# Position and token rows spread on TensorE, fold matrices built from the identity, in a hybrid decoder layer on eight cores

## The chip, the cores and the metric

The kernel runs on all 8 cores of one Trainium2 chip. The cores do not exchange data: each one computes 64 of the 512 positions, and the outputs are joined at the end. The metric is the device time in microseconds of the slowest core. Cores 0 to 3 lie on one die, 4 to 7 on the other.

## The reference, cut to what matters

One decoder layer with two sub-layers. The change touches three inputs of it: the rotary angles (from `positions`), the causal order of the tokens for the decay of the linear attention, and the way in which the last result is put together.

```python
def rotary(t, positions):
    inv_freq = ROPE_THETA ** (-jnp.arange(half, dtype=jnp.float32) / half)
    ang = positions.astype(jnp.float32)[..., None] * inv_freq
    cos, sin = jnp.cos(ang)[:, :, None, :], jnp.sin(ang)[:, :, None, :]
...
def reference(x, c, positions, w_ada, b_ada, w_in, ...):
    mod = jax.nn.silu(c) @ w_ada[layer] + b_ada[layer]
    sh1, sc1, g1, sh2, sc2, g2 = [m[:, None, :] for m in jnp.split(mod, 6, axis=-1)]
    u = x * (1.0 + sc1) + sh1
    y = token_mixer(u, positions, ...)        # gated linear attention and dilated attention
    x = layer_norm(DEEPNORM_ALPHA * x + (1.0 + g1) * y, ln1_g, ln1_b)
    u = x * (1.0 + sc2) + sh2
    y = conv_ffn(u, w_up, conv_w, conv_b, w_down)
    return layer_norm(DEEPNORM_ALPHA * x + (1.0 + g2) * y, ln2_g, ln2_b)
```

`x` is 512 x 2048, `w_ada` 2048 x 12288, `w_up` 2048 x 11264, `w_down` 5632 x 2048, all in f32.

## The kernel before

Every core reads all weights, some 316 MB, through a ring of blocks of 1 MB (128 partitions x 2048 f32): five slots, and eight in the feed-forward part. SP issues these loads in one fixed order and waits, before each, until the slot's last reader is done. Two kinds of block go through the ring. An "ada" block is a slice of `w_ada`: DVE multiplies it with silu(c), which stands on all partitions (`csil`), and sums it to one column of `mod` (line 859); then the slot is free. A "w" block is weights: ACT copies each half to a rounded high part (`wH`, line 594), DVE subtracts to get the low part (`wL`, line 851), then the slot is free, and PE multiplies high and low parts (`three`, three products per tile, line 1156 for all matmuls).

All engines follow one list, `PLAN`: each engine walks through the same steps and does its share of each, so a step that waits holds up what stands behind it on its engine. The first steps are `angles` and `spans`, then for k = 0 to 15 the loads of x, two ada blocks, and the modulated input `u` (DVE line 901, ACT line 597 for the high part `uH`, DVE line 906 for the low part `uL`), with PE's products of `w_first` one k behind. After that come the rest of the keys (`ka`), queries, attention, the output projection and the feed-forward part (`ua`, `ug`, `dn` blocks).

Ahead of the list stands a small prelude. SP loads the row c (8 KB) to one partition, and PE spreads it over 128 partitions by a product of a row of ones with it, four banks of 512 columns; each such f32 product shows as two passes. ACT takes silu of the four banks to `csil`. ACT's queue loads `posi` (positions) and `toks` (token numbers), both already repeated over 128 partitions on the host, 256 KB each. DVE turns positions into angles (lines 914 to 922, nine steps after the cast) and compares token numbers to `spanH` (line 927, four instructions).

The `fold` tile holds four 128x128 matrices: three put the two halves of the partitions together at the end, the fourth adds alpha times the residual. Step `rows_in` loads it on ACT's queue (line 774), and PE waits for it in step `skip`, near the end.

Of the kernel before, what the change touches and what calls it, by code (L numbers as in the profile page):

```python
# [22 lines left out]
ACT = mybir.ActivationFunctionType  # L23
F32 = mybir.dt.float32
F32R = mybir.dt.float32r
I32 = mybir.dt.int32
# [3 lines left out]
P = 128  # L30
D = 2048
T = 512
KT = D // P
TT = T // P
OWN = T // CORES
# [9 lines left out]
ALPHA = 2.0 ** 0.25  # L45
# [18 lines left out]
V_INVF, V_SGN, V_RMS, V_LNEPS, V_ONE, V_REAL = 128, 129, 130, 131, 132, 133  # L64
V_TOK, V_SPAN, V_HIST = 134, 138, 142
# [19 lines left out]
FIRST_HALF = {(what, i): h for h, (what, i, part) in reversed(list(enumerate(HALVES)))}  # L85
# [16 lines left out]
def make_plan():  # L102
# [140 lines left out]
    def at(half, *steps):  # L243
        due.setdefault(half, []).extend(steps)
# [10 lines left out]
    at(FIRST_HALF["ug", 0], ("rows_in", 0))  # L255
    for n in range(LN_PIECES):
        start = FIRST_HALF["dn", n // 2] + 4 * (n % 2)
        at(start, ("lnrow", n))
        at(start + 3, ("lnrow_e", n))
# [84 lines left out]
def build(nc, x_t, x_nat, c_in, pos_rows, w_first, w_stream, w_ada_t, w_gate, vec, tok_rows, span_win,  # L344
          win_mask, band_bias, eye, folds, ln_sel, ln_rows, gnorm_rows, out):
# [14 lines left out]
    vecs = sb("vecs", [P, NVEC], F32)  # L360
# [14 lines left out]
    def over(name, shape, dt, kb):  # L375

        return sb(name, shape, dt, at=base + int(kb * 1024) // 32 * 32)
# [8 lines left out]
    posi = over("posi", [P, T], I32, 104)  # L386
# [3 lines left out]
    toks = over("toks", [P, T], F32, 88)  # L390
# [58 lines left out]
        span_ready  # L449
# [12 lines left out]
        ln_vec ln_done ln_ready fold_in x1_step resid_in  # L462
# [54 lines left out]
    VG_BANK, VA_BANK = 4, 2  # L517
    OT_BANK, GROW_BANK = [6, 7, 0, 1], [4, 5]
# [5 lines left out]
    with nc.Block() as block:  # L524
# [46 lines left out]
        def _(act):  # L571
# [16 lines left out]
            for step, i in PLAN:  # L588
# [14 lines left out]
                elif step == "tables":  # L603
                    act.wait_ge(S["pos_step"], 10)
# [165 lines left out]
                elif step == "rows_in":  # L770
# [3 lines left out]
                    act.dma_start(fold[:], folds).then_inc(S["fold_in"], 16)  # L774
# [51 lines left out]
        def _(dve):  # L826
# [3 lines left out]
            def pos(ins):  # L830

                pos_count[0] += 1
                ins.then_inc(S["pos_step"], 1)
                dve.wait_ge(S["pos_step"], pos_count[0])
# [8 lines left out]
            V.memset(glr[:], 1.0).then_inc(S["glr_ones"], 1)  # L843
            dve.wait_ge(S["const_in"], 16)

            for step, i in PLAN:
# [56 lines left out]
                elif step == "ulow":  # L903
# [5 lines left out]
                        .then_inc(S["ul_ready"], 1)  # L909
                elif step == "angles":  # L910

                    ang, turns = tmp4[:, 2, :], tmp4[:, 3, :]
                    dve.wait_ge(S["pos_in"], 16)
                    pos(V.tensor_copy(ang, posi[:]))
                    pos(V.tensor_scalar(ang, ang, vecs[:, V_INVF:V_INVF + 1], None, ALU.mult))
# [7 lines left out]
                elif step == "spans":  # L923

                    dve.wait_ge(S["tok_in"], 16)
                    for s in range(TT):
                        V.tensor_scalar(spanH[:, s, :], toks[:], vecs[:, V_TOK + s:V_TOK + s + 1],
                                        vecs[:, V_SPAN + s:V_SPAN + s + 1], ALU.is_lt, ALU.mult)\
                            .then_inc(S["span_ready"], 1)
# [224 lines left out]
        def _(pe):  # L1154
# [9 lines left out]
            def weights(h):  # L1164
# [5 lines left out]
                if what == "first":  # L1170
# [3 lines left out]
                    if i == 0:  # L1174
                        pe.wait_ge(S["silu_c"], 1)
                    for b in range(GH + FIRST_HEADS):
                        cols = slice(b * P, (b + 1) * P)
                        three(bank(b), hi[:, cols], lo[:, cols], uH[:, i, :], uL[:, i, :], *ends)
# [87 lines left out]
            last.then_inc(S["c_spread"], 1)  # L1266

            for step, i in PLAN:
# [141 lines left out]
                elif step == "skip":  # L1410

                    if i == 0:
                        pe.wait_ge(S["fold_in"], 16)
                        pe.wait_ge(S["resid_in"], 16)
                        pe.wait_ge(S["x1_step"], 3)
                        pe.wait_ge(S["tap_step"], 16 * PAIRS)
# [40 lines left out]
def core_constants(core):  # L1457
# [26 lines left out]
    return columns, {"tok_rows": np.repeat(tok[None].astype(np.float32), P, axis=0), "span_win": span_win,  # L1484
# [119 lines left out]
```

## Time and profile before

| | us |
|---|---|
| median of 3 runs | 973.08 (970.29 to 973.67) |
| span of the profiled execution, slowest core (core 4) | 971.9 |
| spans of the eight cores | 963.6 to 971.9 |
| PE busy, core 4 | 851.3 (88%) |
| DVE busy, core 4 | 847.5 (87%) |
| ACT busy, core 4 | 578.5 (60%) |

The span runs from the first to the last instruction of a core; the time of a run is the device's own, and the profiled execution has no time of that kind recorded beside its span. Busy shares are averages over stages with different limits. The page moves 317.89 MB at a mean of 327 GB/s. Issuing a DMA is not counted as busy; "to landing" is the time from its issue to its arrival.

### The profile page before, as it was taken

What the parts mean: (1) busy time and instruction counts of PE and PEld (TensorE: products, weight loads), DVE (VectorE), ACT (ScalarE), POOL (GpSimd) and SP (SyncE); (2) the same over time, 40 slices, a digit from 0 to 9 for tenths busy, and PEclk for the clock granted to TensorE, in tenths of its full rate; (3) what the DMA queues carried; (4) which work ended last, traced back from release to release, by engine and by line L of the source; (5) the groups of instructions that cost most, each with busy time, mean ns of one, the idle gap of its engine ahead of it and who ended that gap; (6) DMA issues with size and microseconds to landing.
All of it is one profiled execution on the core that took longest, in us unless ns stands there. A gap on an engine that the chain in (4) does not pass through costs nothing.

```text
span 971.9 us, 10749 instructions; the slowest of 8 cores (963.6 to 971.9 us)
## 1 busy us (share of the span) xinstructions
PE 851.3 (88%) x3834; PEld 563.1 (58%) x3834; DVE 847.5 (87%) x1086; ACT 578.5 (60%) x828; POOL 11.4 (1%) x7
## 2 busy tenths in 40 slices
PE   2767879999798889989999789998987999989986
PEld 1545656787455457878875456555544555545553
DVE  6888888778989999988989889988989988879887
ACT  1311212544454555647776599877876877978773
POOL 0000000000000000000000000000004000000000
PEclk9988777788799999999999989999999999999999
DMA  9999999996999999999999999999999999999993
GB/s 278 328 327 334 339 335 340 339 334 214 325 346 342 329 328 335 329 347 342 335 336 341 343 332 342 343 337 337 339 342 335 342 339 346 343 332 343 344 335 107
DMA packets 46778, 317.89 MB, mean 327 GB/s; under 512 B 5283, under 2 KB 5605, under 8 KB 9856
## 3 DMA queue, kind: packets, MB, share of 16 engines
q1 hardware_dynamic: 45074, 311.32, 94.4%
q10 hardware_dynamic: 1651, 5.89, 2.0%
q8 instruction: 31, 0.51, 0.2%
q14 instruction: 22, 0.18, 0.1%
HBM read 316.40 MB, written 0.52 MB: 326 GB/s over the span
## 4 chain that ended last, share of the span: by engine, by line
DMA 45%; DVE 29%; PE 16%; ACT 5%; issue 4%; SPq 0%; DVEq 0%; ACTq 0%
DMA ring<-w_stream 25%; PE ps L1156 16%; DVE wL L851 12%; DMA ring<-w_ada_t 11%; DMA more<-w_stream 9%; DVE ring L859 7%; DVE wLmore L851 4%; ACT wH L594 3%; ACT u2f L796 1%; DVE wsum L1001 0%; DVE kA L954 0%; DVE uL L906 0%; DVE zL L1035 0%; DVE tmp L950 0%; DVE yc L1133 0%
## 5 line engine op out<-in xcount | busy, mean ns | idle before, releaser
L851 DVE TENSOR_TENSOR wL<-ring,wH 128x1024 fp32r<-128x1024 f32 (+1 forms) x230 | 269.2, 1212 | 68.9 <-ACT wH L594 68.0
L594 ACT ACTIVATE wH<-ring 128x1024 fp32r<-128x1024 f32 (+1 forms) x230 | 231.0, 1045 | 130.1 <-DMA ring<-w_stream 101.0
L859 DVE CUSTOM_DVE_ANT_0 ring<-ring,csil 128x2048 f32<-128x2048 f32 x96 | 218.2, 2286 | 13.4 <-DMA ring<-w_ada_t 12.3
L1156 PE MATMUL ps<-uH,wH 128*128 128x512 f32 x208 | 94.9, 456 | 45.3 <-DVE uL L906 24.6
L1156 PE MATMUL ps<-uH,wL 128*128 128x512 f32 x208 | 93.0, 447 | 0.0
L1156 PE MATMUL ps<-uL,wH 128*128 128x512 f32 x208 | 92.7, 446 | 0.0
L851 DVE TENSOR_TENSOR wLmore<-ring,wHmore 128x1024 fp32r<-128x1024 f32 x68 | 85.2, 1301 | 6.9 <-ACT wHmore L594 6.4
L1156 PEld LDWEIGHTS ps<-uH,wH 128*128 128x128 f32 x208 | 45.3, 218 | 64.8 <-issue 31.3
L851 DVE TENSOR_TENSOR wLmore<-more,wHmore 128x1024 fp32r<-128x1024 f32 x64 | 75.1, 1220 | 6.0 <-ACT wHmore L594 5.9
L597 ACT ACTIVATE uH<-tmp,mod 128x512 fp32r<-128x512 f32 x16 | 11.6, 723 | 114.3 <-DVE tmp L901 114.3
L1156 PE MATMUL ps<-wHmore,u2H 128*66 128x512 f32 x176 | 72.1, 409 | 6.1 <-DVE wLmore L851 6.1
L594 ACT ACTIVATE wHmore<-ring 128x1024 fp32r<-128x1024 f32 x68 | 68.7, 1058 | 11.8 <-DMA ring<-w_stream 9.9
L594 ACT ACTIVATE wHmore<-more 128x1024 fp32r<-128x1024 f32 x64 | 64.2, 1053 | 12.5 <-DMA more<-w_stream 11.6
L1156 PE MATMUL ps<-wHmore,u2L 128*66 128x512 f32 x176 | 71.5, 406 | 0.0
L1156 PE MATMUL ps<-wLmore,u2H 128*66 128x512 f32 x176 | 71.4, 406 | 0.0
L1156 PE MATMUL ps<-wH,u2H 128*66 128x512 f32 x176 | 70.0, 398 | 1.5 <-DVE wL L851 1.5
L1156 PE MATMUL ps<-wH,u2L 128*66 128x512 f32 x176 | 70.3, 399 | 0.0
L1156 PE MATMUL ps<-wL,u2H 128*66 128x512 f32 x176 | 69.8, 397 | 0.0
L1156 PE MATMUL ps<-PT,xn 128*128 128x264 f32 x256 | 61.9, 390 | 1.6 <-ACT zt L708 1.6
L1156 PEld LDWEIGHTS ps<-PT,xn 128*128 128x128 f32 x256 | 47.6, 192 | 10.3 <-ACT zt L708 1.8
L1156 PEld LDWEIGHTS ps<-uL,wH 128*128 128x128 f32 x208 | 45.0, 217 | 12.3 <-issue 1.3
L1156 PEld LDWEIGHTS ps<-uH,wL 128*128 128x128 f32 x208 | 45.4, 218 | 11.5 <-issue 1.3
(218 smaller groups left out, 1489.4 us busy)
## 6 DMA issues: line engine op xcount, KB each, us to landing
ring<-w_stream SPq DMA_DIRECT2D x140, 1024.0 KB, 15.4
ring<-w_ada_t SPq DMA_DIRECT2D x96, 1024.0 KB, 12.2
more<-w_stream SPq DMA_DIRECT2D x48, 1024.0 KB, 20.9
ring<-w_first SPq DMA_DIRECT2D x8, 912.0 KB, 13.8
xk<-x_t SPq DMA_DIRECT2D x16, 256.0 KB, 13.7
xn<-x_nat ACTq DMA_DIRECT2D x4, 1024.0 KB, 11.2
ring<-w_stream SPq DMA_DIRECT2D x2, 512.0 KB, 19.5
out<-outf SPq DMA_DIRECT2D x2, 256.0 KB, 2.1
```

The source lines that it names most:

```text
L594: A_(split_half(i)[0][:, 0:size], raw, ACT.Copy).then_inc(S["w_hi"], 1)
L597: A_(uH[:, i, :], tmp4[:, i % 2, :], ACT.Identity, bias=mod[:, SHIFT1 + i:SHIFT1 + i + 1])\
L796: A_(u2f[:, k, :], ps[:, UT_BANK[c % 2], f * Q:(f + 1) * Q], ACT.Identity, scale=lnA[:, 0, k:k + 1], bias=lnA[:, 1, k:k + 1]).then_inc(S[" ...
L851: V.tensor_tensor(lo[:, 0:size], raw, hi[:, 0:size].bitcast(F32), ALU.subtract)\
L859: V.tensor_tensor_reduce(out=slot[:], in0=slot[:], in1=csil[:], scale=1.0, scalar=0.0, op0=ALU.mult, op1=ALU.add, accum_out=mod[:, i:i + 1])\
L1156: return nc.tensor.matmul(out_, lhsT, rhs, start=first, stop=last, skip_group_check=True)
```

## The change

Positions and token numbers come from the host as one row each. PE spreads both rows over the partitions, in the way it spreads c, into banks 5 and 6, which the first weight products use later; DVE casts the row of positions first. The angles and spans read these banks instead of SBUF tiles. The load of `folds` is gone: in a new step `folds`, at the third `ua` unit, DVE clears the tile and ACT writes its blocks from the identity.

```diff
     at(FIRST_HALF["ug", 0], ("rows_in", 0))
+    at(FIRST_HALF["ua", 2], ("folds", 0))
...
-    posi = over("posi", [P, T], I32, 104)
+    posi, posf = over("posi", [1, T], I32, 104), over("posf", [1, T], F32, 106)
...
-    toks = over("toks", [P, T], F32, 88)
+    toks = over("toks", [1, T], F32, 88)
...
+    POS_BANK, TOK_BANK = 5, 6
...
                 elif step == "tables":
-                    act.wait_ge(S["pos_step"], 10)
+                    act.wait_ge(S["pos_step"], 9)
...
-                    act.dma_start(fold[:], folds).then_inc(S["fold_in"], 16)
+                elif step == "folds":
+
+                    act.wait_ge(S["fold_zero"], 1)
+                    A_(fold[:, 3, :], ident[:], ACT.Copy, scale=ALPHA).then_inc(S["fold_step"], 1)
+                    for rows in (slice(0, OWN), slice(OWN, P)):
+                        for m, to, size in ((0, 0, 1.0), (1, OWN, 1.0), (2, 0, 0.5), (2, OWN, 0.5)):
+                            A_(fold[rows, m, to:to + OWN], ident[rows, rows], ACT.Copy, scale=size)\
+                                .then_inc(S["fold_step"], 1)
...
             V.memset(glr[:], 1.0).then_inc(S["glr_ones"], 1)
+            dve.wait_ge(S["pos_in"], 16)
+            V.tensor_copy(posf[:], posi[:]).then_inc(S["row_ready"], 1)
             dve.wait_ge(S["const_in"], 16)
...
+                elif step == "folds":
+                    V.memset(fold[:], 0.0).then_inc(S["fold_zero"], 1)
                 elif step == "angles":

                     ang, turns = tmp4[:, 2, :], tmp4[:, 3, :]
-                    dve.wait_ge(S["pos_in"], 16)
-                    pos(V.tensor_copy(ang, posi[:]))
-                    pos(V.tensor_scalar(ang, ang, vecs[:, V_INVF:V_INVF + 1], None, ALU.mult))
+                    dve.wait_ge(S["rows_spread"], 2)
+                    pos(V.tensor_scalar(ang, bank(POS_BANK), vecs[:, V_INVF:V_INVF + 1], None, ALU.mult))
...
-                    dve.wait_ge(S["tok_in"], 16)
                     for s in range(TT):
-                        V.tensor_scalar(spanH[:, s, :], toks[:], vecs[:, V_TOK + s:V_TOK + s + 1],
+                        V.tensor_scalar(spanH[:, s, :], bank(TOK_BANK), vecs[:, V_TOK + s:V_TOK + s + 1],
...
                     if i == 0:
                         pe.wait_ge(S["silu_c"], 1)
+                        pe.wait_ge(S["pos_step"], 1)
+                        pe.wait_ge(S["span_ready"], TT)
...
             last.then_inc(S["c_spread"], 1)
+            pe.wait_ge(S["tok_in"], 16)
+            mm(bank(TOK_BANK), ones[0:1, :], toks[0:1, :], True, True).then_inc(S["rows_spread"], 1)
+            pe.wait_ge(S["row_ready"], 1)
+            mm(bank(POS_BANK), ones[0:1, :], posf[0:1, :], True, True).then_inc(S["rows_spread"], 1)
...
                     if i == 0:
-                        pe.wait_ge(S["fold_in"], 16)
+                        pe.wait_ge(S["fold_step"], 9)
...
-    return columns, {"tok_rows": np.repeat(tok[None].astype(np.float32), P, axis=0), "span_win": span_win,
+    return columns, {"tok_rows": tok[None].astype(np.float32), "span_win": span_win,
...
-            "pos_rows": np.ascontiguousarray(np.broadcast_to(np.asarray(positions)[0][tok], (P, T))),
+            "pos_rows": np.ascontiguousarray(np.asarray(positions)[0][tok][None]),
```

The order of DVE's instructions at the start of the program, before the change (the names in brackets are the semaphores it waits for; `ISA` on `ring` is the ada product):

```order
2 L843 MEMSET glr 17x512
3 L914 CAST tmp_81<-posi 128x512 [waits pos_in,const_in]
4 L915 TENSOR_SCALAR tmp_81<-tmp_81,vecs 128x512 [waits pos_step]
...
11 L927 TENSOR_SCALAR spanH<-toks,vecs 128x512 [waits tok_in,pos_step]
12 L927 TENSOR_SCALAR spanH<-toks,vecs 128x512 x3
13 L859 ISA ring_49,mod<-ring_49,csil 128x2048 [waits ring0_in,silu_c]
```

And with it:

```order
2 L852 MEMSET glr 17x512
3 L854 CAST posf<-posi 1x512 [waits pos_in]
4 L927 TENSOR_SCALAR tmp_81<-ps,vecs 128x512 [waits rows_spread,const_in]
...
11 L938 TENSOR_SCALAR spanH<-ps,vecs 128x512 [waits pos_step]
12 L938 TENSOR_SCALAR spanH<-ps,vecs 128x512 x3
13 L870 ISA ring_49,mod<-ring_49,csil 128x2048 [waits ring0_in,silu_c]
```

The order of the steps is the same; the first angle now waits for PE (`rows_spread`) instead of a DMA, and five instructions read `ps`.

On PE, at the same place, with the change:

```order
1 L1167 MATMUL ps<-c_row,ones 128x512 [waits ones_ready,c_in]
2 L1167 MATMUL ps<-c_row,ones 128x512 x3
3 L1167 MATMUL ps<-toks,ones 128x512 [waits tok_in]
4 L1167 MATMUL ps<-posf,ones 128x512 [waits row_ready]
5 L1167 MATMUL ps<-uH,wH_54 128x512 [waits pos_step,silu_c,span_ready,ul_ready,w_lo]
```

Rows 3 and 4 are new, and they stand behind all four products of c.

On ACT, at the third `ua` unit of the feed-forward part, with the change:

```order
430 L596 ACTIVATE wHmore_154<-more_162 128x1024 [waits w_used,ring6_in]
431 L827 ACTIVATE sgate<-yc_138 128x256 [waits tap_step]
432 L779 ACTIVATE fold<-ident 128x128 [waits fold_zero]
433 L782 ACTIVATE fold<-ident 64x64 x8
434 L596 ACTIVATE wHmore_155<-more_163 128x1024 [waits w_used,ring7_in]
```

and on DVE, at the same step:

```order
649 L862 TENSOR_TENSOR wLmore_157<-more_162,wHmore_153 128x1024 [waits w_hi]
650 L862 TENSOR_TENSOR wLmore_158<-more_162,wHmore_154 128x1024 [waits w_hi]
651 L922 MEMSET fold 128x512
652 L1158 TENSOR_TENSOR prod<-yc_137,sgate 128x256 [waits vl_ready,sil_ready]
653 L862 TENSOR_TENSOR wLmore_159<-more_163,wHmore_155 128x1024 [waits w_hi]
```

The memset and the nine copies stand between the split of one block and that of the next, ACT's wait on DVE among them; before, the two neighbours followed each other.

## Rows read from the trace of the kernel before

**Rows 1.** The page: DMA share in 40 slices; the chain by engine.

```profile
DMA  9999999996999999999999999999999999999993
DMA 45%; DVE 29%; PE 16%; ACT 5%; issue 4%; SPq 0%; DVEq 0%; ACTq 0%
```

**Rows 2.** Stretches of core 4: length, busy PE, PEld, DVE, ACT, POOL; clock, DMA, GB/s.

```profile
60.00:160.00 100.00, 79.48 (x283) 58.37 (x282) 82.10 (x102) 18.40 (x23) 0.00 (x0) 0.81 1.00 335
160.00:220.00 60.00, 59.22 (x204) 45.45 (x203) 46.33 (x44) 28.92 (x33) 0.00 (x0) 0.77 0.98 333
220.00:235.00 15.00, 15.00 (x59) 12.47 (x58) 11.04 (x14) 5.13 (x7) 0.00 (x0) 0.81 0.42 147
...
564.00:940.00 376.00, 349.17 (x1463) 202.86 (x1462) 334.56 (x437) 303.09 (x410) 11.17 (x3) 0.97 1.00 339
```

**Rows 3.** The chain in order of time, 0 to 300 us: start, us, what.

```profile
156.25 0.67 DVE uL L906
...
165.70 57.91 PE ps L1156 x200
```

**Rows 4.** Timeline of core 4, first 30 us: start, us, engine, line, what.

```profile
3.20 7.19 PE L1156 MATMUL ps<-c_row,ones 1*128 1x512 f32 x8 [3.20 <-DMA c_row<-c_in]
...
4.96 0.48 DVE L915 TENSOR_SCALAR tmp<-tmp,vecs 128x512 f32<-128x512 f32 x1
...
9.97 1.92 DVE L927 TENSOR_SCALAR spanH<-toks,vecs 128x512 f32<-128x512 f32 x4
...
12.34 2.29 DVE L859 CUSTOM_DVE_ANT_0 ring<-ring,csil 128x2048 f32<-128x2048 f32 x1 [0.45 <-ACT csil L585]
...
21.11 2.29 DVE L859 CUSTOM_DVE_ANT_0 ring<-ring,csil 128x2048 f32<-128x2048 f32 x1 [3.01 <-DMA ring<-w_ada_t]
```

**Rows 5.** Timeline of SP's queue: two issues that wait for DVE.

```profile
14.66 0.33 SPq L545 DMA_DIRECT2D ring<-w_first  x1
...
31.12 0.33 SPq L545 DMA_DIRECT2D ring<-w_ada_t  x1
```

**Rows 6.** DMA issues of rows 5, and the last: count, KB, us to landing.

```profile
ring<-w_first SPq DMA_DIRECT2D x1, 912.0 KB, 14.8
...
ring<-w_ada_t SPq DMA_DIRECT2D x1, 1024.0 KB, 11.8
...
out<-outf SPq DMA_DIRECT2D x2, 256.0 KB, 2.1
```

**Rows 7.** DVE by line and form: count, busy us, mean ns, idle before.

```profile
L851 DVE TENSOR_TENSOR wLmore<-more,wHmore 128x1024 fp32r<-128x1024 f32 x64 | 75.1, 1220 | 6.0 <-ACT wHmore L594 5.9
...
L1071 DVE TENSOR_TENSOR yHL<-ps,g2row 128x512 f32<-128x512 f32 x4 | 2.7, 684 | 0.2 <-PE ps L1156 0.2
...
L927 DVE TENSOR_SCALAR spanH<-toks,vecs 128x512 f32<-128x512 f32 x4 | 1.9, 543 | 0.0
...
L843 DVE MEMSET glr<- 17x512 f32 x1 | 0.5, 485 | 0.0
L915 DVE TENSOR_SCALAR tmp<-tmp,vecs 128x512 f32<-128x512 f32 x1 | 0.5, 485 | 0.0
```

**Rows 8.** DVE's waits, 57 to 160 us: us in total, times, longest.

```profile
DVE ring L859 <- DMA ring<-w_ada_t: 7.0, 10, 1.8
```

**Rows 9.** ACT by line and form, columns as in rows 7.

```profile
L752 ACT ACTIVATE diag<-ident,mod 128x128 f32<-128x128 f32 x16 | 5.1, 389 | 0.0
```

**Rows 10.** Timeline of ACT, 625 to 650 us.

```profile
630.42 2.01 ACT L594 ACTIVATE wHmore<-ring 128x1024 fp32r<-128x1024 f32 x2 [1.14 <-DMA ring<-w_stream]
...
641.58 1.27 ACT L814 ACTIVATE yc<-ps,vecs 128x64 f32<-128x64 f32 x4
```

**Rows 11.** DMA issues, 700 to 900 us.

```profile
more<-w_stream SPq DMA_DIRECT2D x25, 1024.0 KB, 20.8
```

**Rows 12.** Spans and mean granted clock of two cores.

```profile
core 4: 971.9 us, clock 0.932
...
core 6: 963.6 us, clock 0.955
```

More of the change, by code:

```diff
@@ L344, in build @@
 def build(nc, x_t, x_nat, c_in, pos_rows, w_first, w_stream, w_ada_t, w_gate, vec, tok_rows, span_win,
-          win_mask, band_bias, eye, folds, ln_sel, ln_rows, gnorm_rows, out):
+          win_mask, band_bias, eye, ln_sel, ln_rows, gnorm_rows, out):
     used = [nc.sbuf_base + 31 - (nc.sbuf_base + 31) % 32]
@@ L448, in build @@
     names = """c_in const_in eye_in pos_in gate_in span_in mask_in gnorm_in tok_in last_in xn_in row_in out_done
-        span_ready
+        span_ready row_ready rows_spread
         ones_ready c_spread silu_c
@@ L461, in build @@
         y_step stat_step sd_ready rstd_ready n_ready n_done uf2_ready halo_ready u2h_ready u2l_ready
-        ln_vec ln_done ln_ready fold_in x1_step resid_in
+        ln_vec ln_done ln_ready fold_zero fold_step x1_step resid_in
         h_ready ht_done base_ready tap_step sil_ready prod_ready vh_ready vl_ready
@@ L1566 @@
         ln_sel[r, r, OWN:2 * OWN] = 1.0
-    one, zero = np.eye(OWN), np.zeros((OWN, OWN))
-    folds = np.stack([np.block([[one, zero], [one, zero]]), np.block([[zero, one], [zero, one]]),
-                      np.block([[one, one], [one, one]]) / 2, ALPHA * np.eye(P)],
-                     axis=1).astype(f32)
     eye = np.zeros((P, 2, P), f32)
@@ L1577 @@
     shared = {"c_in": np.ascontiguousarray(np.asarray(c).reshape(1, D)), "w_first": w_first, "w_stream": w_stream,
-              "w_ada_t": w_ada_t, "w_gate": w_gate, "eye": eye, "folds": folds, "ln_sel": ln_sel,
+              "w_ada_t": w_ada_t, "w_gate": w_gate, "eye": eye, "ln_sel": ln_sel,
               "ln_rows": ln_rows, "gnorm_rows": gnorm_rows}
@@ L1589 @@
             "x_nat": np.ascontiguousarray(tiles(xo)),
-            "pos_rows": np.ascontiguousarray(np.broadcast_to(np.asarray(positions)[0][tok], (P, T))),
+            "pos_rows": np.ascontiguousarray(np.asarray(positions)[0][tok][None]),
             "vec": own_vec, **own_constants, **shared})
     order = ("x_t x_nat c_in pos_rows w_first w_stream w_ada_t w_gate vec tok_rows span_win win_mask "
-             "band_bias eye folds ln_sel ln_rows gnorm_rows").split()
+             "band_bias eye ln_sel ln_rows gnorm_rows").split()
     nc = bacc.Bacc("TRN2", target_bir_lowering=False, num_devices=CORES, dynamic_dma_scratch_size=1024)
```

## The prediction

> **What bounds the kernel now.** I read the page first. The DMA row of the slices is at its highest digit nearly everywhere, and DMA is also the largest share of the chain of work [rows 1]. Then the stretches of the slowest core, core 4 [rows 2]: from 60 to 160 us the DMA share is 1.00 at 335 GB/s, from 564 to 940 us it is 1.00 at 339 GB/s. So for most of the span the time is bytes over rate. There is one hole, 220 to 235 us, where the share falls to 0.42 while PE is busy for all of its 15.00 us.
>
> The chain in order of time says where that hole comes from [rows 3]: the last low part of u, for k = 15, is ready at 156.9 us, then PE works off its backlog, 57.91 us of it in one piece from 165.70 us, and only after that do the split-weight buffers and so the ring come free. Whatever moves u(15) moves PE's backlog, the hole, and all that streams after it, by the same amount. The time is thus set by three things: when u(15) is ready, how long PE then needs, and the bytes that stream from 235 us on.
>
> Last, the first 30 us, because the change rewrites them [rows 4]. DVE does the angles and the spans until 11.9 us, beside PE's spreading of c (3.20 to 10.39 us) and ACT's silu, and starts its first ada product at 12.34 us. The preparation is hidden now, to within 0.5 us. Its third product starts at 21.11 us, after 3.01 us of waiting for a DMA.
>
> **Part 1, bytes.** Positions and token numbers shrink from 256 KB to 2 KB each, and the 256 KB of fold matrices are not loaded. That is 0.52 MB at the start and 0.26 MB at 573 us. At 335 and 339 GB/s [rows 2]: 1.6 us and 0.8 us, together 2.3 us if all of it lay on the path. The 0.8 us lies in a stretch with a DMA share of 1.00, so I count all of it: **-0.8 us**. The 1.6 us are looked at below, since the same edit makes DVE late.
>
> **Part 2, the spreading.** PE does two more products of one row with ones, behind the four of c. The eight passes of c took 7.19 us [rows 4], 0.90 us a pass; four more are 3.6 us, so they end at 10.39 + 3.6 = 14.0, say 13.9 us, since the passes overlap by a little. csil does not wait for them, its semaphore is raised before. PE has nothing else to do until 30 us, so PE itself pays nothing. But DVE now waits for both rows before its first angle: it starts at 13.9 instead of 4.96 us. The cast of one row of 512 ahead of it, under 0.5 us like the angle at 4.96 us, is hidden behind that wait.
>
> From the first angle to the first span DVE took 9.97 - 4.96 = 5.01 us, the spans 1.92 us [rows 4]. Five of these instructions now read PSUM instead of SBUF. The span took 543 ns from SBUF; no instruction of this form reads PSUM in the trace, so I bound it: at least the 543 ns as now, at most the 684 ns of a product that reads the same 128x512 from PSUM, plus two columns of scalars at 0.06 us each (543 with two against 485 ns with one) [rows 7]: 0.80 us. The nearest row is the 684 ns; I take 0.20 us more for each of the five. So DVE needs 5.2 + 2.7 = 7.9 us (6.9 to 8.2), and the first ada product starts at **21.8 us (20.8 to 22.1)** in place of 12.34: 9.5 us later.
>
> A rule speaks against this edit. The Trainium skill, "VectorE: DVE Perf Modes", section "Why PSUM operands drop a tier", says that a PSUM operand holds fp32 instructions to one element a cycle, where a single SBUF operand allows two. The rows fit it so far (543 ns from SBUF for one tensor, 684 ns from PSUM), and no row has this form from PSUM. By the rule the five stand at the upper part of my range; were it not to hold, the start would be 20.8 us and the sum 1.0 us lower.
>
> **Part 3, what becomes of the 9.5 us.** First product to third took 5.75 us of DVE work, without its waits, so the third now starts at 21.8 + 5.75 = 27.6 us against 21.11: the 3.01 us that DVE waited there are used up, and **6.4 us (5.4 to 6.7)** of lag are left. Two things can still cover them.
>
> The first is the DMA queue. SP waits for DVE to free the ring. The first such load was issued at 14.66 us and landed 14.8 us later; an ada block issued at 31.12 took 11.8 us, the least of those issued from 14 to 60 us [rows 5, 6]. A transfer by itself needs far less: 256 KB land in 2.1 us at the end, of which 0.8 us are bytes, so 1.3 us are fixed, and 1 MB needs 1.3 + 3.1 = 4.4 us, 912 KB 4.1 us. The rest is queueing, and that is slack: 10.7 us for the first load, which will be issued 9.5 us later, and 7.4 us for the second, which will be 6.4 us late. Both still come before the queue runs dry, with 1.2 and 1.0 us to spare. So the stream is not late, but of the 1.6 us that the missing bytes give it, it keeps only about 1.0.
>
> The second is DVE's own idle time: between 57 and 160 us it waits 7.0 us for ada blocks [rows 8]. A lag of 6.4 us fits, with 0.6 us to spare. So u(15) comes 0.6 us earlier, by the smaller of the two margins: **-0.6 us** (from -1.6 if the lag is 5.4, to +0.3 with cores that start later).
>
> **Part 4, folds on chip.** One memset of 128x512 on DVE (0.485 us, the row of the 17x512 one [rows 7]) and nine copies on ACT of 128x128 and 64x64: the diagonal copies of 128x128 took 0.389 us [rows 9], so at most 3.5 us, and 2.9 us if they follow each other like four of 128x64 in 1.27 us [rows 10]. ACT also waits for DVE to reach the memset: two low parts of 1.22 us each and the memset, 2.9 us [rows 7]. Queued behind it on ACT are the high parts of the next weights, and DVE waits for these; on SP the next blocks. ACT waits about 1.1 us for a DMA before pairs of high parts there [rows 10], and blocks of the feed-forward stretch land 20.8 us after their issue [rows 11], against 4.4 us needed. Some 6 us of delay are under that cover of 16 us: **0**. If the cover were gone it would cost the 6 us. PE's wait at the end is on ACT's copies instead of a DMA, both some 300 us earlier: 0.
>
> **The sum.** -0.8 - 0.6 = -1.4 us. The profiled execution has a span of 971.9 us; the median of the timed runs is 973.08, 1.2 us above, which I take for what lies around the span. 971.9 - 1.4 = 970.5, and with 1.2: **971.7 us**. A measurement of this kernel can tell about 0.5% (4.9 us) from no change, so this is "same".
>
> **The rivals.**
> A, the lag is not absorbed, and the kernel is slower. The place is DVE up to 156 us; from 60 to 160 us it is busy for 82 of 100 us [rows 2]. Its 7.0 us of waits are a sum of ten, the longest 1.8 [rows 8]; if they shrink because the loads that DVE frees come late too, the lag reaches u(15). Then PE's backlog starts late and all behind it. Price with nothing absorbed: +6.4 - 0.8 = +5.6, so 978.7 us. It decides from a first product later than about 22.4 us, the 21.8 and the 0.6 to spare. For it: both margins are under 1.2 us. Against it: the bounds of the start end at 22.1.
> B, the clock. PE's backlog on core 4 ran at a granted clock of 0.77 from 160 to 220 us [rows 2], between the levels of 1.2 and 2.4 GHz; core 6 had a mean of 0.955 over its span and ended at 963.6 us, 8.3 us earlier than core 4 at 0.932 [rows 12]. The change shifts PE's first bursts by some 6 us, so the grants can fall otherwise. If the slow cores ran like core 6: 963.6 + 1.2 - 0.8 = 964 us. Against it: the three timed runs lie within 3.4 us, so the slowest core's state repeats.
> C, all bytes count. The lag costs nothing and 2.3 us are saved: 970.8 us.
> D, it doesn't do what it says: the bytes weren't on the path and the lag is absorbed: 973 us. Both C and D are "same".
>
> **How the numbers follow.** My forecast with C and D, all within 0.5%: 0.77. A, and anything between it and the forecast that passes 977.9 us: 0.15. B, below 968.2 us: 0.08. The range goes from 967 (some of B, or C with a cheaper queue at the start) to 978 (most of A).
>
> **What would show it.** First ada product near 21.8 us, third near 27.6; spans of about 0.74 us each; no hole in the DMA share from 20 to 40 us; DVE's waits for ada blocks from 57 to 160 us nearly gone; u(15) within a microsecond of 156.9; nothing visible around the copies of the folds. A hole in DMA near 25 us, or u(15) several microseconds late, would show A; a granted clock near 1.00 from 160 to 220 us on cores 2 to 5 would show B.

## The result, and the profile after

The changed kernel needs 975.72 us (median) against 973.08: the ratio is 1.0033 with a 95% interval of 1.0020 to 1.0047, so +3.2 us (+1.9 to +4.6). The forecast was -1.4 us: the sign was wrong, by an amount that is within half a per cent of no change and inside the range (967 to 978). In a second comparison the same kernel came out at 1.0007 (0.9986 to 1.0028), so the size is known to a microsecond or two only, and the stages below tell more than the whole. TensorE's granted clock differed too: the mean over the cores of the runs compared is 0.919 for the changed kernel in the first comparison and 0.942 in the second, where the kernel before had 0.933.

The page after is that of core 3, the slowest one, with the same two lines as [rows 1]:

```profile
DMA  7999999996999999999999999999999999999990
...
PE 52%; DVE 29%; DMA 11%; issue 4%; ACT 4%; DVEq 0%; ACTq 0%
```

The chain is now half PE: in this execution all eight cores ran at a lower granted clock than in the execution of before, core 3 at 0.879 over its span (0.929 before). Core 4, from which the rows of before come, is the one compared below, though its clock is lower too (0.932 before); spans and clocks, as [rows 12]:

```profile
core 3: 978.2 us, clock 0.879
core 4: 970.7 us, clock 0.900
```

Core 4 is 1.2 us shorter than before. So it shows where the start lost time, but not what that cost the whole.

Stretches of core 4 after, columns as in [rows 2], the first 2-us steps added:

```profile
20.00:22.00 2.00, 0.00 (x0) 0.00 (x0) 2.00 (x4) 0.00 (x0) 0.00 (x0) 1.00 0.87 317
22.00:24.00 2.00, 0.00 (x0) 0.00 (x0) 2.00 (x3) 0.00 (x0) 0.00 (x0) 1.00 0.05 22
24.00:26.00 2.00, 0.00 (x0) 0.00 (x0) 2.00 (x2) 0.00 (x0) 0.00 (x0) 1.00 0.60 128
20.00:60.00 40.00, 19.84 (x73) 14.52 (x74) 36.34 (x47) 9.05 (x12) 0.00 (x0) 0.98 0.91 297
60.00:160.00 100.00, 82.55 (x289) 60.84 (x290) 85.24 (x107) 19.13 (x24) 0.00 (x0) 0.80 1.00 337
220.00:235.00 15.00, 15.00 (x58) 12.47 (x58) 11.05 (x14) 5.13 (x7) 0.00 (x0) 0.81 0.48 162
564.00:940.00 376.00, 366.10 (x1453) 214.43 (x1452) 336.51 (x439) 306.36 (x419) 11.19 (x3) 0.89 1.00 341
```

The new thing stands in the second row: from 22 to 24 us the DMA share is 0.05. Over 20 to 60 us it is 0.91 and 297 GB/s, where the kernel before has 0.99 and 330 GB/s. From 60 to 160 us the share is 1.00 in both kernels, at 335 and 337 GB/s: what was not moved by 60 us was not made up in that stretch. The hole at 220 to 235 us [rows 2] is still there.

Timeline of core 4 after, the first 30 us, as [rows 4]:

```profile
2.67 7.19 PE L1167 MATMUL ps<-c_row,ones 1*128 1x512 f32 x8 [2.67 <-DMA c_row<-c_in]
...
9.66 1.91 PE L1167 MATMUL ps<-toks,ones 1*128 1x512 f32 x2
...
11.37 1.91 PE L1167 MATMUL ps<-posf,ones 1*128 1x512 f32 x2
...
13.40 0.75 DVE L927 TENSOR_SCALAR tmp<-ps,vecs 128x512 f32<-128x512 f32 x1 [10.96 <-PE ps L1167]
...
18.67 2.97 DVE L938 TENSOR_SCALAR spanH<-ps,vecs 128x512 f32<-128x512 f32 x4
21.55 2.28 DVE L870 CUSTOM_DVE_ANT_0 ring<-ring,csil 128x2048 f32<-128x2048 f32 x1
...
27.02 2.28 DVE L870 CUSTOM_DVE_ANT_0 ring<-ring,csil 128x2048 f32<-128x2048 f32 x1
```

PE takes the two rows right behind c, DVE starts its first angle at 13.40 us, its spans take 0.74 us each (from one start to the next: 2.97 / 4), and the first ada product is at 21.55 us, the third at 27.02.

SP's issues that wait for DVE, as [rows 5] (a row of two runs from the start of the first to the end of the second; one issue takes 0.33 us, so the second load of w_first was issued at 5.11 + 19.09 - 0.33 = 23.87 us):

```profile
5.11 19.09 SPq L547 DMA_DIRECT2D ring<-w_first  x2
...
26.08 3.58 SPq L547 DMA_DIRECT2D ring<-w_ada_t  x2
```

And its landing, as [rows 6] (count, KB, us):

```profile
ring<-w_first SPq DMA_DIRECT2D x1, 912.0 KB, 4.9
```

It landed 4.9 us after its issue, not 14.8: nothing was left ahead of it. By 23 us all that SP had issued before it, 5.92 MB, had been moved (DMA view of the first 23 us: packets, MB, share):

```profile
q1 hardware_dynamic: 1154, 5.92, 84.5%
```

DVE's waits for ada blocks from 57 to 160 us, as [rows 8]: 3.8 us in place of 7.0.

```profile
DVE ring L870 <- DMA ring<-w_ada_t: 3.8, 7, 1.2
```

The chain in order of time of core 4, as [rows 3] (start, us, what). From the first product to 65 us it runs through DVE's work (with ACT's high part ahead of DVE's low part in two places) and no block; then blocks come in:

```profile
19.39 2.24 DVE spanH L938 x3
...
27.10 2.20 DVE ring L870
...
62.96 2.20 DVE ring L870
65.20 14.39 DMA ring<-w_ada_t
...
167.04 56.63 PE ps L1167 x200
```

u(15) is ready later: its low part starts at 158.2 us on the mean of the eight cores (157.0 to 159.6), before at 156.0 (154.7 to 157.2). On core 4 it is 158.2 against 156.2, and PE's backlog in one piece starts at 167.04 us against 165.70. On this core it ends at the same time as before, 223.7 us (167.04 + 56.63) against 223.6: the clock from 160 to 220 us was 0.79 against 0.77, and the 2 us are gone behind it.

What u(15) costs is seen over many cores. A straight-line fit to the 104 profiled cores of the thirteen executions in the table below gives, as an estimate, 1.0 us of a core's span for each microsecond of its u(15), and 1.1 us for each 0.01 by which its mean granted clock is lower.

ACT at the new step (as [rows 10]): it waits 2.25 us for the memset and copies for 1.70 us in all. The DMA share of 564 to 940 us stays at 1.00.

```profile
621.96 0.31 ACT L779 ACTIVATE fold<-ident 128x128 f32<-128x128 f32 x1 [2.25 <-DVE fold L922]
622.18 1.39 ACT L782 ACTIVATE fold<-ident 64x64 f32<-64x64 f32 x8
```

### The profile page after: what moved, and what is told of

It reads as the page before. It is cut to its first block, busy times and chain, and to the rows that moved or that the text cites. A ratio compares the mean times of both kernels' runs of the same rounds, so it can differ in the third digit from the quotient of the medians.

```text
span 978.2 us, 10766 instructions; the slowest of 8 cores (966.2 to 978.2 us)
## 1 busy us (share of the span) xinstructions
PE 882.7 (90%) x3838; PEld 586.7 (60%) x3838; DVE 851.9 (87%) x1087; ACT 585.5 (60%) x837; POOL 11.4 (1%) x7
## 3 DMA queue, kind: packets, MB, share of 16 engines
q10 hardware_dynamic: 1223, 5.11, 1.7%
## 4 chain that ended last, share of the span: by engine, by line
PE 52%; DVE 29%; DMA 11%; issue 4%; ACT 4%; DVEq 0%; ACTq 0%
PE ps L1167 51%; DVE ring L870 10%; DVE wL L862 8%; DMA ring<-w_stream 6%; DMA ring<-w_ada_t 5%; ACT wH L596 2%; DVE wLmore L862 2%; DVE tmp L912 1%; DVE uL L917 1%; DVE zL L1046 1%; PE ps L1462 1%; ACT u2f L805 1%; DVE wsum L1012 0%; DVE kA L965 0%; DVE tmp L961 0%
## 5 line engine op out<-in xcount | busy, mean ns | idle before, releaser
L596 ACT ACTIVATE wH<-ring 128x1024 fp32r<-128x1024 f32 (+1 forms) x230 | 233.5, 1046 | 115.4 <-DMA ring<-w_stream 75.1
L1167 PE MATMUL ps<-wH,u2H 128*66 128x512 f32 x176 | 76.0, 432 | 2.0 <-DVE wL L862 2.0
L1167 PE MATMUL ps<-wHmore,u2H 128*66 128x512 f32 x176 | 75.4, 428 | 2.0 <-DVE wLmore L862 2.0
L1167 PE MATMUL ps<-wH,u2L 128*66 128x512 f32 x176 | 75.8, 431 | 0.0
L1167 PE MATMUL ps<-wL,u2H 128*66 128x512 f32 x176 | 75.6, 429 | 0.0
L1167 PE MATMUL ps<-wHmore,u2L 128*66 128x512 f32 x176 | 74.8, 425 | 0.0
L1167 PE MATMUL ps<-wLmore,u2H 128*66 128x512 f32 x176 | 74.8, 425 | 0.0
```

The lines of the kernel that those rows point to most:

```text
L596: A_(split_half(i)[0][:, 0:size], raw, ACT.Copy).then_inc(S["w_hi"], 1)
L1167: return nc.tensor.matmul(out_, lhsT, rhs, start=first, stop=last, skip_group_check=True)
```

## The experiments

Three theories were put up. **T1**: DVE's late start lets the DMA queue run dry at 22 us, the stream of blocks is late, and u(15) with it. **T2**: the fold matrices made on chip cost the time. **T3**: the shifted start changes PE's granted clock. Rival A of the prediction, in the form "DVE's lag itself reaches u(15)", is set against T1 from the fifth run on. Ratios are to the kernel before, on the same chip; "u(15)" and "third product" are means over the eight cores of one execution.

**1. The folds alone.** The kernel before with this part of the change only (step `folds` at the third `ua` unit, no load of `folds`):

```diff
-                    act.dma_start(fold[:], folds).then_inc(S["fold_in"], 16)
+                    act.wait_ge(S["fold_zero"], 1)
+                    A_(fold[:, 3, :], ident[:], ACT.Copy, scale=ALPHA).then_inc(S["fold_step"], 1)
...
```

> The kernel before with the fold matrices made on chip, and nothing else of the change: the start of the program is that of before. Theory T1 (the change loses its time because DVE's late first ada product, 21.55 us instead of 12.34, lets the DMA queue run dry near 22 to 25 us): the folds save their 0.26 MB, -0.8 us, ratio about 0.999, and u(15) stays near 156 us on all cores. Rival T2 (the memset and the nine copies between two weight splits of the feed-forward stretch cost the time): about +3 us, ratio 1.003, and a lower DMA share near 600 us. Rival T3 (the shifted start changes what clock PE is granted later): no difference, ratio 0.999 to 1.000.

Ratio 0.9981 (0.9960 to 1.0002), u(15) at 155.4 us. That is -1.9 us, with an interval (-3.9 to +0.2) that holds the -0.8 and leaves out +3: T2 falls. The copies stand there as in the changed kernel (ACT waits 2.39 us for the memset).

**2. The rows alone.** The changed kernel, with the folds loaded as before:

```diff
-                    act.wait_ge(S["fold_zero"], 1)
-                    A_(fold[:, 3, :], ident[:], ACT.Copy, scale=ALPHA).then_inc(S["fold_step"], 1)
...
+                    act.dma_start(fold[:], folds).then_inc(S["fold_in"], 16)
```

> The changed kernel with the fold matrices loaded by DMA as before: the rows are spread on TensorE, the rest is as before. T1: DMA share in 22 to 24 us near 0.05 as in the changed kernel, u(15) at 158 us on most cores instead of 156, and the whole kernel +3 to +4 us against before (ratio 1.003 to 1.004). T2: the loss is in the folds, so here -1.6 to 0 us (ratio 0.998 to 1.000) although DVE starts late.

Ratio 1.0032 (1.0012 to 1.0051), u(15) at 158.7 us, DMA share in 22 to 24 us 0.19. The loss is in the rows, as T1 has it.

**3. The rows ahead of c.** The changed kernel with PE's products in another order, and nothing else:

```diff
+            pe.wait_ge(S["ones_ready"], 1)
+            pe.wait_ge(S["row_ready"], 1)
+            mm(bank(POS_BANK), ones[0:1, :], posf[0:1, :], True, True).then_inc(S["rows_spread"], 1)
+            pe.wait_ge(S["tok_in"], 16)
+            mm(bank(TOK_BANK), ones[0:1, :], toks[0:1, :], True, True).then_inc(S["rows_spread"], 1)
             pe.wait_ge(S["c_in"], 16)
-            pe.wait_ge(S["ones_ready"], 1)
             for b in range(4):
                 last = mm(bank(b), ones[0:1, :], c_row[0:1, b * T:(b + 1) * T], True, True)
             last.then_inc(S["c_spread"], 1)
-            pe.wait_ge(S["tok_in"], 16)
...
```

> The changed kernel with one edit: PE spreads the two rows ahead of c instead of behind it. The same instructions and bytes. Positions are cast by 2.5 us, so PE would spread rows from about 2.7 to 6.3 us and c to about 13.5, csil would be ready near 15, and DVE does angles and spans beside that, so its first ada product starts near 15.3 us instead of 21.55. T1: no hole at 22 us, u(15) 1 to 2 us earlier than in the kernel before (fewer bytes), and the whole is faster than before by 1 to 2.4 us: ratio 0.9975 to 0.999. T2: still about +3 us, ratio 1.003.

Ratio 0.9974 (0.9954 to 0.9993), u(15) at 153.9 us. Its timeline:

```profile
2.65 2.04 PE L1167 MATMUL ps<-posf,ones 1*128 1x512 f32 x2 [2.65 <-DVE posf L854]
...
4.48 1.91 PE L1167 MATMUL ps<-toks,ones 1*128 1x512 f32 x2
...
6.19 7.03 PE L1167 MATMUL ps<-c_row,ones 1*128 1x512 f32 x8
...
13.26 1.88 ACT L587 ACTIVATE csil<-ps 128x2048 f32<-128x2048 f32 x1 [10.22 <-PE ps L1167]
15.16 2.29 DVE L870 CUSTOM_DVE_ANT_0 ring<-ring,csil 128x2048 f32<-128x2048 f32 x1 [0.42 <-ACT csil L587]
```

PE spreads the rows while it would otherwise wait for c, DVE does angles and spans while PE spreads c, and the first product waits for csil, at 15.16 us. There is no hole:

```profile
22.00:24.00 2.00, 0.00 (x0) 0.00 (x0) 2.00 (x4) 0.00 (x0) 0.00 (x0) 1.00 0.98 327
20.00:60.00 40.00, 25.74 (x94) 18.89 (x95) 36.07 (x47) 9.77 (x13) 0.00 (x0) 0.96 0.99 332
```

The same instructions and bytes as the changed kernel, in another order on one engine, are faster than it, by 0.6% (0.9974 against 1.0033) or 0.3% (against 1.0007), and u(15) is 4.3 us earlier. That is the main evidence that the loss is DVE's late start and not the PSUM operands, the folds or the bytes. T3 was not tried by itself. The clock does move the whole, but not as a fixed effect of the change, which had 0.919 in one comparison and 0.942 in the other (rival B below).

**4. The preparation later.** ACT copies the two spread rows to SBUF, the spans go behind u(0), the angles and tables behind u(15):

```diff
-    base = [("angles", 0), ("spans", 0)]
+    base = []
...
         base += [("ada", SCALE1 + k), ("u", k)]
+        if k == 0:
+            base.append(("spans", 0))
...
-        if k == 1:
-            base.append(("tables", 0))
...
+    base.append(("angles", 0))
     fill()
-    base += [("keys", 0)]
+    base += [("tables", 0), ("keys", 0)]
...
+            act.wait_ge(S["rows_spread"], 2)
+            A_(tokB[:], bank(TOK_BANK), ACT.Copy).then_inc(S["rows_kept"], 1)
+            A_(posB[:], bank(POS_BANK), ACT.Copy).then_inc(S["rows_kept"], 1)
```

> A version meant to beat both: as the changed kernel, but ACT, idle then, copies the two spread rows from PSUM to SBUF; DVE does the spans only after u(0), in its wait for the third ada block, and the angles and the tables after u(15). First ada product near 11.9 us (as soon as csil is there). T1: no hole at 22 us, u(15) at 154 to 155.5 us, -2 to -2.5 us in all, ratio 0.9975 to 0.998. T2: about +1 to +3 us. If the moved angles and tables (7 us of DVE from 157 us on) hold up PE's backlog there, the gain at u(15) is lost by 200 us: ratio 0.999 to 1.000.

Ratio 0.9975 (0.9957 to 0.9993), u(15) at 153.8 us.

```profile
11.69 2.29 DVE L875 CUSTOM_DVE_ANT_0 ring<-ring,csil 128x2048 f32<-128x2048 f32 x1 [9.19 <-ACT csil L589]
13.08 0.60 ACT L591 ACTIVATE tokB<-ps 128x512 f32<-128x512 f32 x1 [1.54 <-PE ps L1172]
...
17.16 1.91 DVE L943 TENSOR_SCALAR spanH<-tokB,vecs 128x512 f32<-128x512 f32 x4
...
18.99 2.28 DVE L875 CUSTOM_DVE_ANT_0 ring<-ring,csil 128x2048 f32<-128x2048 f32 x1
```

The first product starts at 11.69 us, and the third at 18.99, 8 us earlier than in the changed kernel. The angles now start at 153.90 us, in the stretch of PE's backlog; the whole shows no cost of that. It beats both kernels, but not run 3: from 20 us on the stream is full in both.

**5 and 6. A lag alone.** The kernel before, with 17 (26) extra spans ahead of the real ones, each waited for:

```diff
                     dve.wait_ge(S["tok_in"], 16)
+                    for n in range(17):
+                        pos(V.tensor_scalar(spanH[:, 0, :], toks[:], vecs[:, V_TOK:V_TOK + 1],
+                                            vecs[:, V_SPAN:V_SPAN + 1], ALU.is_lt, ALU.mult))
                     for s in range(TT):
```

> The kernel before with 17 extra span instructions of 128x512 on DVE ahead of its first ada product (about 0.5 us each, results overwritten), and nothing of the change: the same bytes as before, DVE late by about 8.4 us, so a first product near 20.7 us and the second load of w_first issued near 23.0. The first loads hold 0.52 MB (1.6 us) more than in the changed kernel, whose queue was empty from about 22.1 us, so here it is empty from about 23.7, and a load begins to move about 1 us after its issue. T1 (the hole counts, not DVE's lag): hole under 0.5 us, u(15) at 156.0 to 157 us on the mean of cores (before: 156.0), the whole 0 to +1 us, ratio 0.999 to 1.001. Rival A (DVE's lag itself reaches u(15)): the third product is about 5 us late, u(15) near 161, ratio 1.005.

> As the run with 17, with 26 extra instructions: first product near 25.2 us, second load of w_first issued near 27.5, so it moves from 28.5 on. T1: a hole of about 4.5 us between 23.7 and 28.5 us, u(15) later than before by 3.5 to 5 us (159.5 to 161), the whole +3.5 to +5.5 us, ratio 1.0035 to 1.0055. Rival A: the third product is 9.5 to 10 us late, u(15) near 165.5, ratio 1.010. If neither a hole nor a lag counts, ratio 1.000.

With 17: ratio 1.0016 (0.9993 to 1.0039), u(15) at 159.0 us. With 26: 1.0084 (1.0051 to 1.0116), u(15) at 164.6 us. Both misses began with the dose: an extra span takes 0.58 us, not 0.5, since each waits for the one before, and on core 4 the vectors landed nearly 2 us late too, so the lag was 11.2 us there instead of 8.4:

```profile
11.77 9.86 DVE L927 TENSOR_SCALAR spanH<-toks,vecs 128x512 f32<-128x512 f32 x17
...
23.50 2.29 DVE L859 CUSTOM_DVE_ANT_0 ring<-ring,csil 128x2048 f32<-128x2048 f32 x1
```

With 26 the lag is 15.3 us on core 4, and the hole some 8 us, of which these rows are six:

```profile
24.00:26.00 2.00, 0.00 (x0) 0.00 (x0) 1.85 (x5) 0.00 (x0) 0.00 (x0) 1.00 0.04 15
26.00:28.00 2.00, 0.00 (x0) 0.00 (x0) 2.00 (x5) 0.00 (x0) 0.00 (x0) 1.00 0.02 4
28.00:30.00 2.00, 0.00 (x0) 0.00 (x0) 2.00 (x3) 0.00 (x0) 0.00 (x0) 1.00 0.00 0
```

From 17 to 26 the third product moves by 5.2 us (28.1 to 33.3) and u(15) by 5.6: past the point where the queue is empty a lag costs its full length. From before to 17 the third product moves by 7.6 us and u(15) by 3.0: some 4.6 us are absorbed. So a lag alone, with no other part of the change, makes u(15) late, from a certain length on. As the doses were larger than planned, neither run tells T1 from A: with 26 u(15) is 8.5 us late, which is the hole of 8 us as well as the third product's 12.8 us less what is absorbed.

**7. The constants early.** The changed kernel with ACT's seven loads of constants at the start:

```diff
+            for to, of, arrived in constants:
+                act.dma_start(to, of).then_inc(S[arrived], 16)
             act.wait_ge(S["ones_ready"], 1)
...
-                    if i < len(constants):
-                        to, of, arrived = constants[i]
-                        act.dma_start(to, of).then_inc(S[arrived], 16)
```

> The changed kernel with one edit: ACT issues its seven loads of constants (585 KB, 1.8 us at 330 GB/s) at the very start instead of one behind each of the first seven u. DVE's start stays at 21.5 us, the third product at 27 us; the same bytes in all. T1: the queue has 1.8 us more to do, so the hole of about 2.9 us from 22.1 us shrinks to about 1.1 us, u(15) 1 to 1.8 us earlier than in the changed kernel (156.5 to 157.2 against 158.2), and the whole 1 to 1.8 us faster than it: ratio to before 1.0015 to 1.0025. Rival A (DVE's lag sets u(15)): u(15) stays at 158.2, ratio 1.0033.

Ratio 0.9972 (0.9950 to 0.9994), u(15) at 155.4 us: 2.8 us earlier than in the changed kernel, more than expected. Against the kernel before, the whole gained more than u(15) did (2.7 against 0.6 us); the mean granted clock of its runs was 0.951, that of the kernel before 0.940. The hole is smaller:

```profile
22.00:24.00 2.00, 0.00 (x0) 0.00 (x0) 2.00 (x3) 0.00 (x0) 0.00 (x0) 1.00 0.63 255
20.00:60.00 40.00, 19.45 (x73) 13.99 (x74) 36.33 (x47) 9.06 (x12) 0.00 (x0) 1.00 0.95 317
```

SP's issues stand where they stood after the change (26.08 there; 59.05), so DVE is as late as it was:

```profile
26.06 3.58 SPq L547 DMA_DIRECT2D ring<-w_ada_t  x2
...
59.03 3.20 SPq L547 DMA_DIRECT2D ring<-w_ada_t  x2
```

And DVE's waits on core 4 from 20 to 160 us are now these, with no wait for an ada block among them (on the other cores 0.6 to 2.4 us of such waits are left):

```profile
DVE wL L861 <- ACT wH L598: 13.3, 8, 1.7
```

This answers rival A in its plain form. With the third product at 27.0 us, DVE needs 126.8 us from there to u(15) on this core when no ada block is late (153.76 - 26.99; the 13.3 us for ACT are in it, and the kernel before has them too). So the lag alone would let u(15) come at 153.8 us here. In the changed kernel the same third product is followed by u(15) at 158.2 us, 4.4 us later, and DVE waits 3.8 us for ada blocks there.

**8. The spans later.** The changed kernel with the spans behind u(0), still read from PSUM:

```diff
-    base = [("angles", 0), ("spans", 0)]
+    base = [("angles", 0)]
...
+        if k == 0:
+            base.append(("spans", 0))
```

> The changed kernel with one edit: DVE's four spans (2.97 us from PSUM) stand behind u(0) instead of ahead of the first ada product. First product at 18.6 us instead of 21.55, the second load of w_first issued near 20.9 us, so it moves from about 21.9 on, while the queue is empty only from 22.1. T1: no hole; u(15) at 154 to 155.5 us; faster than before, ratio 0.9975 to 0.999. Rival A: DVE has the same work ahead of its third product, which stays at 27 us, so u(15) stays near 158 and the ratio at 1.003.

Ratio 1.0019 (0.9999 to 1.0040), u(15) at 158.1 us: here T1 missed, and the run went as rival A said. SP's issues:

```profile
5.48 15.95 SPq L549 DMA_DIRECT2D ring<-w_first  x2
...
23.32 6.46 SPq L549 DMA_DIRECT2D ring<-w_ada_t  x2
...
32.32 5.14 SPq L549 DMA_DIRECT2D ring<-w_ada_t  x2
```

Only the second load of w_first and the ada block behind it come earlier (21.1 and 23.3 us instead of 23.9 and 26.1). All later ones stand where they were (32.32 against 32.21 us), because DVE's third product is still at 27 us. So the queue of this core is not empty at 22 us (on cores 1 and 3 the share from 22 to 24 us is 0.5), but it stays shallow, and the stream loses at a share near one what it lost in the hole:

```profile
20.00:22.00 2.00, 0.00 (x0) 0.00 (x0) 2.00 (x3) 0.00 (x0) 0.00 (x0) 1.00 0.74 285
22.00:24.00 2.00, 0.00 (x0) 0.00 (x0) 1.93 (x5) 0.00 (x0) 0.00 (x0) 1.00 0.91 255
25.00:30.00 5.00, 0.00 (x0) 0.00 (x0) 5.00 (x8) 0.16 (x1) 0.00 (x0) 1.00 0.94 245
20.00:60.00 40.00, 18.90 (x73) 13.56 (x73) 36.33 (x48) 9.06 (x12) 0.00 (x0) 1.00 0.96 293
```

T1 must be put wider: it isn't the hole as such, it is the bytes that are moved by the time the stream is saturated. That wording came after this result; runs 9 and 10 were forecast with it.

**9 and 10. Constants early without a hole.** The edit of run 7 made to the kernel before, and to run 3.

> The kernel before with one edit: ACT issues its seven loads of constants (585 KB) at the very start instead of one behind each of the first seven u. Nothing else. In the changed kernel the same edit brought u(15) from 158.2 to 155.4 us, 2.8 us, although only 1.8 us of transfer went into the hole. Theory F (it filled the hole: what counts is the bytes moved by 60 us, wherever they lie): here there is no hole, the same bytes are only moved in another order, and nothing changes: u(15) at 155.5 to 156.5 us, ratio 0.9995 to 1.0005. Rival G (constants in small packets hold up the weight blocks beside which they are loaded, and cost more there than at the start): u(15) 1 to 2 us earlier, near 154.5, ratio 0.998 to 0.999.

> The two best single edits together: the changed kernel with PE spreading the two rows ahead of c, and ACT's seven loads of constants at the very start. Theory F: as with the rows first alone, since that has no hole to fill: u(15) near 153.9 us and a ratio to before of 0.9974. Rival G: u(15) near 152.5, ratio 0.996. With DVE alone as the bound (it needs 126.8 us from the third product to u(15) where it never waits for a DMA, as in the changed kernel with early constants) u(15) could not come before 20.8 + 126.8 = 147.6 us.

To the kernel before: 0.9980 (0.9956 to 1.0004), u(15) at 155.5 us, 0.5 earlier. To run 3: 0.9972 (0.9951 to 0.9993), u(15) at 153.2 us, 0.7 earlier than run 3. Without a hole the edit brings 0.5 to 0.7 us, with one 2.8: most of run 7 is the hole (theory F). That the rest is the constants' place (rival G) is not shown: run 1, which starts as the kernel before does, was 0.6 us earlier than it too, and the two executions of the changed kernel differ by 0.5. Run 10 is not told apart from run 3 in the whole.

**11. The changed kernel again.**

> The changed kernel once more, unedited, beside the two others on their chip: first product at 21.5 us, u(15) near 158.2 on the mean of the cores. If the whole is the shift of u(15) less the 0.8 us of the fold matrices, +2.2 - 0.8 = +1.4 us, ratio 1.0015; if something else of the change costs too, +3.2 us as in the first comparison, ratio 1.0033.

1.0007 (0.9986 to 1.0028), u(15) at 158.8 us. It holds the 1.0015 of the first expectation and leaves out the 1.0033 of the second, but the first comparison's interval (1.0020 to 1.0047) and this one overlap from 1.0020 to 1.0028.

**All of them by one measure.** The DMA view of the first 60 us gives what each queue moved (packets, MB, share); of core 4 after:

```profile
q1 hardware_dynamic: 3111, 16.87, 88.6%
q10 hardware_dynamic: 305, 0.25, 1.6%
```

MB is the sum of these two queues, SP's and ACT's, less the 0.52 MB of full-size rows where a kernel loads them; mean over eight cores. "By bytes" is 153.9 + (18.45 - MB) / 0.336: the u(15) of run 3, plus what is missing against it at the 336 GB/s of 60 to 160 us.

```
kernel               third product    MB by 60 us   u(15)   by bytes   ratio
before                    20.5          18.00       156.0    155.2     1
after (1)                 27.0          16.89       158.2    158.5     1.0033
after (11)                27.0          16.78       158.8    158.9     1.0007
1  folds only             19.9          18.08       155.4    155.0     0.9981
2  rows only              27.0          16.77       158.7    158.9     1.0032
3  rows first             20.8          18.45       153.9      -       0.9974
4  preparation later      19.2          18.44       153.8    153.9     0.9975
5  lag 17                 28.1          16.56       159.0    159.5     1.0016
6  lag 26                 33.3          14.86       164.6    164.6     1.0084
7  constants early        27.0          17.56       155.4    156.5     0.9972
8  spans later            27.0          17.16       158.1    157.7     1.0019
9  before, const. early   22.8          18.17       155.5    154.7     0.9980
10 3, const. early        21.0          18.65       153.2    153.3     0.9972
```

Over 11 us of u(15) the bytes moved by 60 us give it to within 1.1 us, and run 7, with the largest miss, shows that the time of the third product does not. In most runs the bytes and DVE's lag move together; runs 7 and 9 part them (in run 9 the third product is 2.3 us later than before, and u(15) is not).

## Why the prediction was wrong, by its own steps

**Part 2 held.** The passes of PE ended at 11.37 + 1.91 = 13.28 us (13.9 forecast), the spans took 0.74 us from PSUM instead of 0.543 us from SBUF (0.74 forecast), the first product came at 21.55 us (21.8), the third at 27.02 (27.6). The rows from PSUM are the ones that the prediction lacked, and they agree with the rule of the Trainium skill, "VectorE: DVE Perf Modes", section "Why PSUM operands drop a tier". That the 0.74 us came out is in part luck: the row of 684 ns by which it was sized is a product of two tensors, and such a product from SBUF takes as long (0.69 us for `cosT`, line 934, in the kernel before), so that row had no price of PSUM in it. Runs 3 and 8 read PSUM as the changed kernel does and run 3 is faster than before, so this price was not the loss.

**The step that failed is the first cover of Part 3**: "Both still come before the queue runs dry, with 1.2 and 1.0 us to spare. So the stream is not late". The second load of w_first was issued at 23.87 us, and the queue moved next to nothing from 22 us on. The slack of 10.7 us had been read from the time from issue to landing (14.8 us, less 4.1 for the transfer itself). That is not how much work stands ahead: the first load of w_first landed 17.9 us after its issue in the changed kernel and 21.4 before, so it landed at 23.0 us instead of 26.2, 3.2 us earlier (2.7 on the mean of the cores), though only 1.6 us of bytes had gone from ahead of it (2.0 us at the 265 GB/s of the start). The rest is the loads issued behind it, which in the kernel before shared the engines with it from 15 us on. Means over the cores show it: in run 5, with the bytes of before ahead of it and the next load put off from 14.9 to 25.0 us, it landed at 25.2 us against 26.1; in run 4, with the bytes of the changed kernel and the next load at 14.1 instead of 23.8 us, at 24.5 against 23.4. A count of bytes, from the same trace, would have shown the hole: ahead of SP's first wait stand four ada blocks of 1024 KB, 912 KB of w_first, two x tiles of 256, 249 of vectors and 12 of rows and c, 5781 KB or 5.92 MB. At the 265 GB/s of the first 20 us in the trace of before 5.30 MB are gone by 20 us, and the rest takes 1.9 us at 330: empty at 21.9 us. So the slack of the first load was 21.9 - 14.66 = 7.2 us where the prediction had 10.7, and the load was to be 9.5 us late. The forecast's own start of 21.8 us, plus 2.3 for the product, issues the load at 24.1.

The same step took the two covers one after the other, and the bytes saved as a gain that the late loads leave in part. But the bytes saved are what empties the queue 1.6 us earlier: they went into the hole.

**The second cover held in size, but it wasn't the bound.** DVE's idle time does take up a lag of about 6 us: in run 7 the waits for ada blocks are gone on core 4 and at most 2.4 us on the others, and u(15) is at 155.4 on the mean, no later than before. In the changed kernel 3.8 us of waits are left, because the blocks they wait for are late themselves. "-0.6 us" at u(15) was +2.2 (+2.7 in run 11). That what moves u(15) moves all behind it "by the same amount" holds over the cores, by the fit of 1.0 us for each, but not on core 4, where the backlog ended when it did before.

**Part 4 and Part 1's 0.8 us held as far as they can be seen.** ACT waited 2.25 us for the memset (2.9 forecast) and copied for 1.70 (2.9 to 3.5); the DMA share there stayed at 1.00. Run 1 gives -1.9 us with an interval that holds both -0.8 and 0.

**The rivals.** A was nearest, in mechanism too: "if they shrink because the loads that DVE frees come late too". They did, from 7.0 to 3.8 us. Its price of +5.6 us was too high, as of the lag of 5.9 us on core 4 only 2.0 reached u(15), and its point of decision, a first product later than 22.4 us, was too late: it had decided by 21.55. B, the clock, doesn't make u(15) late, since u(15) follows the bytes. But the whole follows both: by the fit 0.01 of clock is worth as much as a microsecond of u(15), and the changed kernel's runs had 0.919 in one comparison and 0.942 in the other. So B is not excluded as a part of the whole. C, that all bytes count, fits runs 3 and 4: -2.5 us (-4.5 to -0.7 in run 3) against its -2.3. It needs a DVE that starts in time.

**The sum as measured**: +2.2 us at u(15), less 0.8 for the folds, is +1.4. The two comparisons gave +3.2 (1.9 to 4.6) and +0.7 (-1.4 to +2.7). In the second the changed kernel had 0.009 more clock than the kernel before, by the fit about 1 us, so at an equal clock it would be near +1.7. In the first its clock was 0.919; of the kernel before only the profiled execution has a clock on record there, 0.942 on the mean of its cores. How much of the +3.2 is clock stays open.

## What to carry to other kernels

How much a stream can bear of a late consumer is read from bytes in flight over the rate of that stretch, not from the time that one transfer took from issue to landing. Bytes taken out of the head of a stream shorten that cushion by their own length, so a change that saves them must keep the first consumer as early as it was. Here the order of two products on an idle engine decided the sign at u(15), 153.9 against 158.2 us where the kernel before has 156.0: work that is needed by a busy engine's preparation goes ahead of the long operand for which everything waits anyway.

## What had not been expected of the hardware

- A load's landing is put off by loads issued after it, here by about 1 us: 26.1 us before against 25.2 in run 5 with the same bytes ahead of it, and 24.5 in run 4 against 23.4 in the changed kernel.
- A shallow queue moves less at nearly the same busy share: in run 8, 245 GB/s at 0.94 from 25 to 30 us (245 to 284 over the cores), where full stretches have 335 to 341 at 1.00. Why the engines' packets take longer there wasn't tried and stays open.
- In the kernel before itself, the cores whose clock from 160 to 220 us was 0.77 to 0.79 (2 to 5) have a DMA share of 0.42 to 0.52 from 220 to 235 us and spans of 969.2 to 971.9 us; those at 0.95 to 1.00 have 0.79 to 0.85 and 963.6 to 968.2 us. So the hole at 220 us goes with the clock.
- Run 7 gained about a microsecond more at u(15) than its bytes explain. Two executions with the same start differ by 0.5 to 0.6 us; what the rest is stays open.
